# Compressing keys and values: pairs of positions on 128 partitions, both groups in the moving columns

### Which function is being tuned?

```python
def compress_tokens(z, pe, w1, w2):      # z: (B, 256, G=2, D=64), w1: (32 * 64, 64), w2: (64, 64)
    chunks = z.reshape(B, S // CMP_STRIDE, CMP_STRIDE, G, D)                   # stride 16
    blocks = jnp.concatenate([chunks[:, :-1], chunks[:, 1:]], axis=2)          # 15 blocks of 32 positions
    blocks = blocks + pe[None, None, :, None, :]
    flat = jnp.transpose(blocks, (0, 1, 3, 2, 4)).reshape(B, -1, G, CMP_BLOCK * D)
    return jax.nn.gelu(flat @ w1) @ w2

kc = compress_tokens(kc_raw, pe_k, w1_k, w2_k)
vc = compress_tokens(vc_raw, pe_v, w1_v, w2_v)
```

### What does the change do?

`zc` gets three slots of 128 columns: each half of the partitions holds two positions' parities, even and odd, of its own group, written by eight additions on 64 partitions instead of four on 128. Two DMAs on GpSimd's queue, 128 KB each, copy one parity of each group to the other half of the partitions, so that 128 partitions hold a pair of positions. TensorE waits for both. It then takes 16 pairs of positions, for keys and for values, with both groups in the moving columns: 32 products of 128 rows, 64 weight columns and 30 moving columns. Keys come out on partitions 0 to 63 and values on 64 to 127, so the second product is split by groups (four products for two). `w1` is loaded once (two DMAs of 512 KB).

```diff
@@ -303,6 +303,7 @@
     dve_step, act_step, pool_step = sem("dve_step"), sem("act_step"), sem("pool_step")
     lnp_landed = sem("lnp_landed")
     first_tile_done = sem("first_tile_done")
+    pairs_landed = sem("pairs_landed")
     acc_done = sem("acc_done")
     var_ready, std_ready = sem("var_ready"), sem("std_ready")
     x_ready = sem("x_ready")
@@ -451,7 +452,7 @@
             PN["mix", l, "upper"] = rg.take(TAIL, dmas=0, over=(acc_done, 1 + l))
             for i in range(len(IN_PANELS)):
                 if i == 3:
-                    PN["mix", l, "w1"] = rg.take(3, dmas=4, over=mixP.after("cmp1", l))
+                    PN["mix", l, "w1"] = rg.take(3, dmas=2, over=mixP.after("cmp1", l))
                 PN["mix", l, "in", i] = rg.take(i % 3, dmas=HEADS if i == Q_PANEL else 1, over=mixP.after(PANEL_END[i], l))
             PN["mix", l, "out", 0] = rg.take(1, dmas=GROUPS + 1, over=mixP.after("wo0", l))
             PN["mix", l, "out", 1] = rg.take(2, dmas=GROUPS + 1, over=(acc_done, 1 + l))
@@ -1343,9 +1344,9 @@
     kT = cv.take(2, SEQ)
     vv = cv.take(2, NT, P)
     gates = cv.take(NT, 3 * HEADS)
-    zc = cv.take(2, 2, SEQ)
-    g1 = cv.take(2, CMP_STRIDE)
-    g1rep = cv.take(HEADS, CMP_STRIDE)
+    zc = cv.take(2, 2, 3, P)
+    g1 = cv.take(GROUPS, CMP_STRIDE)
+    g1rep = cv.take(GROUPS, HEADS, CMP_STRIDE)
     kcT = cv.take(CMP_STRIDE)
     vblk = cv.take(REP, GROUPS, HD)
     u_sb = cv.take(NT, 256)
@@ -1411,9 +1412,8 @@
         for i, (c0, n) in enumerate(IN_PANELS):
             if i == 3:
                 pn = PN["mix", l, "w1"]
-                dst = slot_of(pn).rearrange("p (v j o) -> p v j o", v=2, o=HD)
-                load_panel(sp, pn, [(dst[d * HD:(d + 1) * HD, v], A["cmp_w1"][l, v].rearrange("(j d) o -> d j o", d=HD))
-                                    for v in range(2) for d in range(2)])
+                dst = slot_of(pn)[:, 0:HALF].rearrange("p (v j o) -> p v j o", v=2, o=HD)
+                load_panel(sp, pn, [(dst[:, v], rows(A["cmp_w1"][l, v])) for v in range(2)])
             pn = PN["mix", l, "in", i]
             if i == Q_PANEL:
@@ -1595,16 +1595,16 @@
         w1 = PN["mix", l, "w1"]
         pe.wait_ge(*landed(w1))
         pe.wait_ge(*mixV.after("zc", l))
+        pe.wait_ge(pairs_landed, 32 * (l + 1))
         pe.wait_ge(*mixA.after("gates", l))
-        w1v = slot_of(w1).rearrange("p (v j o) -> p v j o", v=2, o=HD)
-        for v in range(2):
-            for j in range(CMP_BLOCK):
-                late, pos = divmod(j, CMP_STRIDE)
-                for g in range(GROUPS):
-                    part = group_rows(g)
-                    src = zc[part, v, late, :].rearrange("p (c j) -> p c j", j=CMP_STRIDE)[:, late:late + N_CMP, pos]
-                    mm = pe.matmul(bank(0)[part, v * CMP_STRIDE:v * CMP_STRIDE + N_CMP], w1v[part, v, j, :], src,
-                                   start=j == 0, stop=j == CMP_BLOCK - 1)
+        w1v = slot_of(w1)[:, 0:HALF].rearrange("p (v j o) -> p v j o", v=2, o=HD)
+        for j in range(CMP_BLOCK // 2):
+            late, pos = divmod(j, CMP_STRIDE // 2)
+            for v in range(2):
+                src = zc[:, v, late, 0:3:2, :].rearrange("p g (c j) -> p g c j", j=CMP_STRIDE // 2)
+                dst = bank(0)[group_rows(v), 0:GROUPS * CMP_STRIDE].rearrange("p (g c) -> p g c", g=GROUPS)
+                mm = pe.matmul(dst[:, :, 0:N_CMP], w1v[:, v, j, :], src[:, :, late:late + N_CMP, pos],
+                               start=j == 0, stop=j == CMP_BLOCK // 2 - 1)
         mm.then_inc(*mixP.inc("cmp1", l))
         turn_p(0)
         turn_p(1)
@@ -1614,10 +1614,13 @@
         values(1).then_inc(*mixP.inc("v1", l))
         scores(3)
         pe.wait_ge(*mixA.after("g1", l))
-        pe.matmul(bank(0)[:, 64:64 + CMP_STRIDE], w2bd[:, 2 * l, :], g1[:, 0, :], start=True, stop=True)
+        for g in range(GROUPS):
+            pe.matmul(bank(0)[group_rows(g), 64:64 + CMP_STRIDE], w2bd[0:HD, 2 * l, 0:HD], g1[0:HD, g, :], start=True, stop=True)
         pe.wait_ge(*mixV.after("g1rep", l))
-        pe.matmul(bank(0)[:, P:2 * P], g1rep[:, :, :].rearrange("p h n -> p (h n)"), w2bd[:, 2 * l + 1, :],
-                  start=True, stop=True).then_inc(*mixP.inc("cmp2", l))
+        for g in range(GROUPS):
+            mm = pe.matmul(bank(0)[:, P + g * HD:P + (g + 1) * HD], g1rep[HD:P, g, :, :].rearrange("p h n -> p (h n)"),
+                           w2bd[HD:P, 2 * l + 1, HD:P], start=True, stop=True)
+        mm.then_inc(*mixP.inc("cmp2", l))
         pe.wait_ge(*mixV.after("oC1", l))
         tokens(half(3, 0), 5, 0, 256, 0)
         pe.wait_ge(*mixV.after("vblk", l))
@@ -1746,7 +1749,8 @@
         copy_p(1)
         act.wait_ge(*mixP.after("cmp1", l))
         act.wait_ge(*mixG.after("zeros", l))
-        act.activation(g1[:, :, 0:N_CMP], bank(0)[:, 0:2 * CMP_STRIDE].rearrange("p (v n) -> p v n", v=2)[:, :, 0:N_CMP],
+        act.activation(g1[:, :, 0:N_CMP],
+                       bank(0)[:, 0:GROUPS * CMP_STRIDE].rearrange("p (g n) -> p g n", g=GROUPS)[:, :, 0:N_CMP],
                        ACT.Gelu_apprx_tanh).then_inc(*mixA.inc("g1", l))
         exps(2)
         exps(3)
@@ -1832,11 +1836,13 @@
         dve.wait_ge(*mixP.after("kcvc", l))
         for v in range(2):
             for late in range(2):
-                ins = dve.tensor_tensor(
-                    zc[:, v, late, :].rearrange("p (c j) -> p c j", j=CMP_STRIDE),
-                    bank(2)[:, v * SEQ:(v + 1) * SEQ].rearrange("p (c j) -> p c j", j=CMP_STRIDE),
-                    pe_col[:, 2 * l + v, late * CMP_STRIDE:(late + 1) * CMP_STRIDE].unsqueeze(1)
-                    .to_broadcast([P, SEQ // CMP_STRIDE, CMP_STRIDE]), ALU.add)
+                for g in range(GROUPS):
+                    part, chunks, pairs = group_rows(g), SEQ // CMP_STRIDE, CMP_STRIDE // 2
+                    ins = dve.tensor_tensor(
+                        zc[part, v, late, g:g + 2, :].rearrange("p i (c j) -> p i c j", j=pairs),
+                        bank(2)[part, v * SEQ:(v + 1) * SEQ].rearrange("p (c j i) -> p i c j", j=pairs, i=2),
+                        pe_col[part, 2 * l + v, late * CMP_STRIDE:(late + 1) * CMP_STRIDE]
+                        .rearrange("p (j i) -> p i j", i=2).unsqueeze(2).to_broadcast([HD, 2, chunks, pairs]), ALU.add)
         ins.then_inc(*mixV.inc("zc", l))
         for t in range(NT):
             dve.wait_ge(*mixA.after(f"sq{t}", l))
@@ -1886,7 +1892,7 @@
         copy_p(1)
         largest(2)
         dve.wait_ge(*mixA.after("g1", l))
-        dve.tensor_copy(g1rep[:, :, :], g1[:, 1, :].unsqueeze(1).to_broadcast([P, HEADS, CMP_STRIDE]))\
+        dve.tensor_copy(g1rep[HD:P, :, :, :], g1[HD:P, :, :].unsqueeze(2).to_broadcast([HD, GROUPS, HEADS, CMP_STRIDE]))\
            .then_inc(*mixV.inc("g1rep", l))
         largest(3)
         dve.wait_ge(*mixP.after("cmp2", l))
@@ -1964,6 +1970,11 @@
         pool.wait_ge(*mixA.after("sr", l))
         pool.tensor_tensor(sr[:, :, :], sr[:, :, :], gla_norm[:, l, :].unsqueeze(1).to_broadcast([P, NT, GLA_H * GLA_V]),
                            ALU.mult).then_inc(*mixG.inc("sr", l))
+
+        moved = zc.rearrange("p v b s n -> p (v b) s n")
+        pool.wait_ge(*mixV.after("zc", l))
+        pool.dma_start(moved[HD:P, :, 0, :], moved[0:HD, :, 1, :]).then_inc(pairs_landed, 16)
+        pool.dma_start(moved[0:HD, :, 2, :], moved[HD:P, :, 1, :]).then_inc(pairs_landed, 16)
```

### What did one profiled run look like?

One profiled execution on the slowest core, in us unless ns is written; L12 is line 12 of the kernel. 1 busy time (PEld: TensorE's weight loads), 2 busy tenths in 40 slices (PEclk: granted clock), 3 DMA queues, 4 the chain that ended last, 5 costly groups with the idle time before them and its releaser, 6 DMA issues.

```text
span 2463.6 us, 32630 instructions
## 1 busy us (share of the span) xinstructions
PE 2375.9 (96%) x12851; PEld 1937.0 (79%) x12851; DVE 1767.0 (72%) x1972; ACT 1269.2 (52%) x1346; POOL 161.5 (7%) x193
## 2 busy tenths in 40 slices
PE   7999999999999999999999998899999999999996
PEld 6878878878878878879956886667888888888875
DVE  4773367857763468859445557968899889898988
ACT  4332344334432444334423444846778778777774
POOL 0000000000000000000010001800000000000010
PEclk9999999999999999999999999899999999999998
DMA  9667349758757167654135554038999999999994
GB/s 331 239 233 173 110 138 294 254 190 273 263 203 185 53 222 268 244 203 148 69 116 183 188 177 148 12 142 292 378 370 385 378 380 376 377 382 378 373 372 188
DMA packets 306306, 596.81 MB, mean 242 GB/s; under 512 B 61759, under 2 KB 97285, under 8 KB 306061
## 3 DMA queue, kind: packets, MB, share of 16 engines
q1 hardware_dynamic: 285970, 521.09, 60.3%
q0 software_dynamic: 19792, 73.95, 8.9%
q10 hardware_dynamic: 428, 0.15, 0.0%
HBM read 589.36 MB, written 5.78 MB: 242 GB/s over the span
## 4 chain that ended last, share of the span: by engine, by line
PE 87%; DVE 7%; ACT 2%; DMA 1%; issue 1%; SPq 0%; ACTq 0%; DVEq 0%
PE psum L919 18%; PE psum L920 18%; PE psum L952 12%; PE psum L1054 6%; PE psum L968 3%; PE psum L1451 3%; PE psum L1458 2%; PE psum L2206 2%; PE psum L1071 2%; PE psum L2939 2%; PE psum L912 1%; PE psum L914 1%; PE psum L913 1%; DVE ring_r L1150 1%; DMA ring<-in_moe_w 1%
## 5 line engine op out<-in xcount | busy, mean ns | idle before, releaser
L1150 DVE TENSOR_TENSOR ring_r<-ring,ring_r 128x2048 fp32r<-128x2048 f32 x286 | 652.2, 2289 | 226.1 <-ACT ring_r L1144 225.8
L1144 ACT CAST ring_r<-ring 128x2048 fp32r<-128x2048 f32 x286 | 546.4, 1912 | 456.7 <-PE psum L952 206.5
L1150 DVE TENSOR_TENSOR ring_r<-ring,tail_r 128x2048 fp32r<-128x2048 f32 x143 | 327.3, 2289 | 100.4 <-ACT tail_r L1144 100.2
L1144 ACT CAST tail_r<-ring 128x2048 fp32r<-128x2048 f32 x143 | 273.2, 1911 | 145.1 <-PE psum L952 66.1
L919 PE MATMUL psum<-ring_r,arena_r 128*128 128x512 f32 (+1 forms) x872 | 336.3, 388 | 7.5 <-issue 4.7
L920 PE MATMUL psum<-ring_r,arena_r 128*128 128x512 f32 (+1 forms) x872 | 331.9, 383 | 0.0
L919 PE MATMUL psum<-ring_r,xT_r 128*128 128x512 f32 (+1 forms) x560 | 210.0, 381 | 0.8 <-ACT pe_col L596 0.8
L920 PE MATMUL psum<-ring_r,z_r 128*128 128x512 f32 (+1 forms) x560 | 207.9, 377 | 0.0
L919 PEld LDWEIGHTS psum<-ring_r,arena_r 128*128 128x128 f32 x872 | 164.4, 189 | 46.1 <-issue 11.7
L920 PEld LDWEIGHTS psum<-ring_r,arena_r 128*128 128x128 f32 x872 | 164.7, 189 | 30.8
L952 PE MATMUL psum<-ring_r,z_r 128*128 128x512 f32 (+1 forms) x840 | 188.8, 369 | 0.0
(11 more groups left out here) (525 smaller groups left out, 3787.8 us busy)
## 6 DMA issues: line engine op xcount, KB each, us to landing
ring<-in_moe_w SPq DMA_DIRECT2D x264, 1024.0 KB, 7.4
arena<-in_ada_w POOLq DMA_DIRECT2D x48, 1024.0 KB, 9.2
ring<-in_ffn_wg SPq DMA_DIRECT2D x44, 1024.0 KB, 7.4
ring<-in_ffn_wu SPq DMA_DIRECT2D x44, 1024.0 KB, 7.6
ring<-in_ffn_wd SPq DMA_DIRECT2D x44, 1024.0 KB, 7.1
ring<-in_ffn_w SPq DMA_DIRECT2D x33, 1024.0 KB, 5.3
ring<-in_mlstm_w_in SPq DMA_DIRECT2D x8, 2048.0 KB, 7.8
ring<-in_mlstm_w_out SPq DMA_DIRECT2D x4, 2048.0 KB, 7.8
```

What stands on the lines that cost most here:

```text
L1144: act.copy(upper[i % UPPERS], place(PN[r.key, i])).then_inc(upper_ready, 1)
L1150: dve.tensor_tensor(low, raw, upper[i % UPPERS], ALU.subtract).then_inc(lower_ready, 1)
```

### How fast was the old version?

| What | Value |
|---|---|
| Time, median of 3 runs | 2464.2 us (2463.63 to 2465.04) |
| Profiled execution: its time, its span | 2465.38 us, 2463.6 us |
| TensorE busy, share of the span | 96% |
| VectorE / ScalarE / GpSimd busy | 72% / 52% / 7% |
| Share of TensorE in the chain that ended last | 87% |
| L1606, the first product of the compression | 512 records in both layers; 10.55 us of the chain in layer 0, 10.11 us in layer 1 |
| L1835, the additions that make `zc` | 4 a layer, median 415 ns |
| Loads of `w1` | 4 a layer, 512 KB each, 10.6 us to landing |

### Did it help?

Change in run time: -0.14%.

The changed kernel takes 2461.3 us (median of 20 runs, 2454.6 to 2464.5) beside 2463.3 us before (20 runs, 2461.2 to 2470.3). The ratio is 0.9986, 95% interval 0.9979 to 0.9992: 2 to 5 us less. (It is the ratio of the means, 2460.5 and 2464.1 us; the two medians alone differ by 2.0 us.) The profiled execution has a span of 2459.0 us.

The account below looks back on a forecast made before the run. TensorE bounds the stretch, with VectorE close behind: at most 3.6 us gained a layer, less 1.5 to 2 us for the clock and perhaps 0.2 us for split products, leaving about 2 us, two layers 4 us: 2460.2 us, range 2456.0 to 2464.3.

Parts of the forecast that it names:

- values(0) can start 3.6 us earlier at most, behind VectorE's copy: Layer 0: VectorE's subtraction ends at 301.35 us, then copy_p(0) takes about 0.7 us, so values(0) starts no earlier than about 302.1 us.
- The transfers hide: Before the compression: transfers land at about 293.5 us, TensorE waits some 2 us and still finishes the compression ahead of VectorE.
- transfers that land 10 us late: Both layers: compression starts after 303 us, TensorE idles at the low clock, about 2469 us; slower by over 0.2%: chance 0.07.
- The compression takes 2.7 to 5.3 us: TensorE, layer 0: 64 records instead of 256, 2.7 us at the old 41 ns each, 5.3 us at twice that.
- The lower clock takes 1.5 to 2 us of each layer: First 3 to 4 us of values(0) and scores(2) run at half speed, losing 1.5 to 2 us of the 3.6.
- a clock that stays up: TensorE's clock does not drop after the compression: 7 us go over the kernel, giving about 2457 us.
- The split second products cost 0.2 us: Second products of the compression, split by groups: perhaps 0.2 us of added cost.
- The sum of 4 us: Whole kernel: about 2 us stay per layer, 4 us over two layers, giving 2460.2 us.
- The other half of the weight load was of no account: Weight load: the removed half frees DMA time that no wait of TensorE shows.

### Why the prediction came close, and which terms were off

**The main cause.** The change took 8.5 us from TensorE in layer 0 (the first products of the compression fell from 10.55 to 2.06 us, some 3 us of it because all of them now run at full clock) and only 1.3 us a layer from its path. The path moved to ScalarE and VectorE: turn_p(0), turn_p(1) and values(0) waited 1.87, 0.73 and 1.14 us for VectorE's results in layer 0, beside 0.79 us for the new transfers; and the lower clock, which had fallen on the small products and the transposes, now fell on values(0) and scores(2), work of the path. Two edits on top of the change show both. The measure is the stretch from the end of the raw keys and values to the end of scores(3), 26.2 us before the change and 24.6 us after it. With five useless products a layer keeping the clock up it took 22.7 us. With the cast and the subtraction of a panel of output weights moved behind the copies that TensorE waits for, it took 23.5 and 22.2 us in the two layers. With that move and three useless products it took 20.5 us, and the kernel 2451.0 us, 0.9955 of the time before the change (0.9941 to 0.9969), where the change alone has 2461.3 us and 0.9986.

**How close it came is in part luck.** The predicted time, 2460.2 us, lies 1.1 us from the measured 2461.3 us, less than the kernel's own runs differ by (2454.6 to 2464.5 us). The forecast took 4 us off a median of 2464.2 us from 3 runs; over 20 runs the kernel before has 2463.3 us. The medians thus differ by 2.0 us, and the traces show 2.6 us gone: the lower base hides nearly 1 us of a gain that was put too high. The bound on values(0) and the cost of the clock were forecast and measured alike; that part is not luck.

**values(0) can start 3.6 us earlier at most, behind VectorE's copy: right.** It starts 17.13 us after the raw keys and values instead of 20.75 us, 3.62 us earlier in layer 0; in layer 1 it is 3.18 us, because before the change the clock fell later there and the compression took 10.11 us. That the bound came from the panel's work on the other engines, and not from TensorE, is shown by moving the panel's cast and subtraction behind the copies: on the changed kernel values(0) comes 1.1 us forward in layer 0, while the kernel before with the same move stays at a ratio of 1.0002. The forecast named VectorE alone; the chain behind its subtraction is ScalarE's, 5.66 us of exponentials and a cast of 1.80 us.

**The transfers hide: right.** The additions ended 3.5 us after the raw keys and values (3.3 us forecast), the transfers landed 2.5 to 2.6 us after their issue, and TensorE waited 0.79 us for them (2 us forecast). In a kernel whose transfers took constants and landed long before, values(0) started at the same hundredth (one run). The figure given for transfers that land 10 us late, about 2469 us, is too low by the forecast's own terms: a start at 303.5 us, 2.7 to 5.3 us of compression and 3.67 us of transposes put values(0) at 309.9 to 312.5 us, 4 to 7 us later a layer, or 2473 to 2478 us. Nothing landed late, so it did not come into play.

**The compression takes 2.7 to 5.3 us: too much, of no effect.** It took 2.06 us, 32 ns a record at a granted clock of 1.00, which only made the next wait longer. The 41 ns behind the 2.7 us is a mean over both clock levels: at full clock the old records took about 29 ns each (some 120 in the first 3.5 us).

**The lower clock takes 1.5 to 2 us of each layer: right, at its upper end.** values(0) and scores(2) took 4.75 us instead of 2.73 us: 2.0 us. With TensorE kept busy in the waits the clock stayed at 1.00, they took 2.8 us, and the two stretches up to mixed(0, 0) were 6.4 us shorter than before the change (7 us forecast for a clock that stays up).

**The split second products cost 0.2 us: mis-sized, about 0.35 us.** The four took 0.81 us in place of 0.65 us for two, and the product behind them (tokens) 3.65 us in place of 3.46 us. That is read from the traces; no kernel undid this part alone. In both layers the time from the end of scores(3) to mixed(0, 0) grew by 0.35 us.

**The sum of 4 us: too large.** Up to mixed(0, 0), where the products with the output weights start, two layers gave 1.25 and 1.33 us, 2.6 us together. In layer 0 that is 3.62 us forward, less 2.02 us for the clock, less 0.35 us. In layer 1 it is 3.18 us, less 1.5 us (before the change values(0) there had already run partly at the lower clock, 1.48 us against 1.01 us), less 0.35 us. The forecast of 2 us a layer had rounded up a sum of 1.4 to 1.9 us; it had taken the clock's cost from the lower half of its range and the second products at 0.2 us.

**The other half of the weight load was of no account: right.** TensorE had no wait for it before, and has none now.

### What carries over to other kernels?

Work taken from the engine at the end of the chain gives no more than the distance to the next engine: add up what that one still has to do before it hands over, and move from it what nobody waits for yet. Here moving one cast and one subtraction was worth nothing before the products were packed, and after it 1.1 us and more a layer, about as much as the packing. A stretch at the lower clock can move when the work before it gets shorter: here it lay on small products and transposes, and after the change 2.0 us a layer were lost on the large products behind them. So idle time on TensorE was not free; look at the granted clock of the stretch behind the gap.

### What did the runs show of the hardware?

- Products of twice the rows and twice the columns took little longer a record: 64 records of 128 rows, 64 weight columns and 30 moving columns took 2.06 us at a granted clock of 1.00 (32 ns each), and the first 120 or so of 64 rows, 64 weight columns and 15 moving columns took 3.5 us at 1.00 (about 29 ns each). All 256 of the latter took 10.55 us (41 ns each), as the clock was 0.69 on average.
- Two transfers of 128 KB inside SBUF on GpSimd's queue took 0.65 to 0.69 us each to issue and 2.5 to 2.6 us to land. The Trainium skill, "DMA: Bandwidth & Descriptors", section "Anatomy of one DMA — SWDGE (gpsimd) path", fits such a DMA as 2.0 us and the bytes over 436 GB/s, which makes an estimate of 2.3 us by that page; the trace agrees within 0.3 us.
- The clock fell (0.56 on average from 297 to 302 us) where TensorE waited between the packed products and the transposes, and stayed at 1.00 where useless products filled the same waits. The Trainium skill, "TensorE: Matmul & The Clock Gate", section "What's actually happening", says that the gate follows how busy TensorE has been recently; these two stretches agree, with 0.56 and 1.00. Before the change, though, the clock fell (0.53 on average from 295 to 302 us) among small products whose records fill the stretch (7.00 of 7.00 us busy), so the busy time of the trace did not tell by itself where the clock would fall.
- The same gap brought the lower clock in one execution and not in another. Far from the change, in the feed-forward block behind the first mixer, TensorE does the same products with the same wait of about 1.2 us in both profiled executions; the kernel before was granted 0.84 there, the changed one 1.00. These are the two windows, the kernel before first:

```profile
490.00:500.00 10.00, 8.84 (x39) 6.02 (x39) 9.23 (x14) 1.90 (x1) 1.10 (x2) 0.84 1.03 379
```

```profile
490.00:500.00 10.00, 8.84 (x46) 6.23 (x46) 9.34 (x14) 1.90 (x1) 1.34 (x2) 1.00 1.03 382
```

  A share of 0.16 of 10 us lost means 3.2 us at half the clock, 1.6 us of full-speed work. The kernel with five useless products a layer had such a patch at 690 us (0.83), where the changed one had 1.00. Span less the two stretches to mixed(0, 0) is 2364.3 us in the profile before, 2362.3 us after, and between 2358.6 and 2362.7 us in the five others. That scatter is as large as the effect of the change, so the stretches tell what a part is worth, and the whole time only after many runs. Why four of the 20 runs of the changed kernel lie at 2455 us, at a mean clock of 0.982 where the others have 0.978 to 0.980, wasn't tried.
